# A hybrid encoder step on eight cores: the second norm's factor applied behind the gate, up and down products, and all weight splitting on VectorE

## The chip, the cores and the metric

The kernel runs on one Trainium2 chip, on all 8 of its cores. One launch computes everything; the cores work on the same weights and exchange nothing while they run. The metric is the device time of the slowest core in microseconds, as a median over executions. The engines of a core are TensorE (PE in the rows; PEld is its weight load), VectorE (DVE), ScalarE (ACT), GpSimd (POOL) and SyncE (SP, which here only issues transfers). Each has its own instruction stream, worked off in order; they meet through semaphores.

## The reference, cut to what matters

The program is one layer: an attention and linear-attention stage that gives `mix`, an output projection, and a SwiGLU feed-forward between two norms. What is touched here is the part behind `mix`:

```python
def _rmsnorm(x, g):
    y = x * lax.rsqrt(jnp.mean(jnp.square(x), axis=-1, keepdims=True) + EPS)
    return y * g

def _swiglu(h, w_gate, w_up, w_down):
    return (jax.nn.silu(h @ w_gate) * (h @ w_up)) @ w_down

y = x + mix @ w_out[layer]
y = y + _swiglu(_rmsnorm(y, norm2_g[layer]), w_gate[layer], w_up[layer], w_down[layer])
out = _rmsnorm(y, final_norm_g)
```

The model width is 1024, the feed-forward width 2816. All arithmetic is float32; there are 2080 frames (2048 of the prompt, 32 new ones).

## The kernel before

Three stages run one after the other on each core: `project`, `attend` and `merge_and_ffn`. Only the last one is changed. In it a core owns 260 frames (`OWN`, every eighth one), held transposed: the partitions are 128 features, a row is 260 frames, and 1024 features are 8 such blocks (`KD`).

**Tiles.** A product is cut into tiles, listed in `TILES`: 8 `out` tiles (t = 0 to 7), then 22 pairs of a `gate` and an `up` tile (t = 8 to 51), then 8 pairs of `down` tiles (t = 52 to 67, each pair sums into one bank). A gate, up or out tile has a depth of 8 blocks, a down tile of 11. Float32 precision is reached with split operands: each weight tile and each activation is split into a high part, rounded to the PE's fp32r type, and a low part, the rest. For each block `product` (line 1860) issues three matmuls (high by high, high by low, low by high), so a tile of depth 8 has 24 matmuls, and a down tile 33. In this document **D(t)** is the moment at which tile t's last matmul is done.

**A weight's way.** SP loads tile t into one of 6 raw slots (`load`, line 1697; the slot is free when the low part of tile t - 6 is made). ACT copies the high part (`high_w`, line 1728) into one of 4 split slots, free when D(t - 4) is past. The low part (`subtract_high`, line 1686) is made by POOL for even t and by DVE for odd t. PE waits for it in `product`.

**Out-projection.** `mix` arrives as `mraw` and is split too (ACT line 1744, DVE line 1793). For each out tile DVE adds the residual (line 1800, `added`), ACT squares the sum (line 1739, `square`), and PE adds it over the features with a matmul against ones (`total`, line 1867), one `total` behind the product of the next tile. When the eighth is done ACT takes the root (line 1732), DVE the reciprocal (line 1784, `invert`), and for each of the 8 blocks DVE scales (line 1780), ACT makes the high part (line 1753) and DVE the low part (lines 1807 and 1809). Tile 8, the first gate tile, needs all of these, block by block.

**Rounds.** A round is one gate and up pair. ACT takes the sigmoid of the gate bank (line 1758), DVE multiplies gate bank and sigmoid (line 1812), then that with the up bank (line 1818, `act_in`); ACT and DVE split it into the operand `a2` of the down product (lines 1762 and 1765, then `low_a`, line 1789).

**End.** Each down pair is added to the residual (line 1823), squared (line 1739), summed by a `total`, then comes the root, the reciprocal, 8 scalings (line 1780) and 8 stores, all issued by SP (line 1709).

Of the kernel before, what the change touches and what calls it, by code (L numbers as in the profile page):

```python
# [1632 lines left out]
def merge_and_ffn(nc, d):  # L1633
    with ExitStack() as ctx:  # L1634
# [13 lines left out]
        inv = sb("inv_n", [P, 2, OWN])  # L1648
        sg = sb("sg_n", [P, 2, OWN])
        act_in = sb("act_in", [P, 2, OWN])  # L1650
# [6 lines left out]
        w_hi, w_lo_even, w_lo_odd, tile_done = sem("w_hi_n"), sem("w_lo_even"), sem("w_lo_odd"), sem("tile_done")  # L1657
        m_hi, m_lo, added, squared, totaled, rooted, inverted = (
            sem("m_hi"), sem("m_lo"), sem("added"), sem("squared_n"), sem("totaled_n"), sem("rooted_n"), sem("inverted_n"))
        scaled, h_hi, h_lo = sem("scaled_n"), sem("h_hi_n"), sem("h_lo_n")  # L1660
        sig, silu, a_made, a_hi, a_lo = sem("sig_n"), sem("silu"), sem("a_made"), sem("a_hi"), sem("a_lo")
# [5 lines left out]

        def wait_low(e, t):

            e.wait_ge(w_lo_odd if t % 2 else w_lo_even, t // 2 + 1)  # L1670
# [12 lines left out]
        def subtract_high(e, t):  # L1683
            k = depth(t)
            e.wait_ge(w_hi, t + 1)
            return e.tensor_tensor(wsp[:, t % SPLIT, LO, 0:k], wraw[:, t % RAW, 0:k], wsp[:, t % SPLIT, HI, 0:k].bitcast(F32), ALU.subtract)  # L1686

        @block.sync
        def _(sp):
# [17 lines left out]
            for k in range(KD):  # L1707
# [5 lines left out]
        def _(pool):  # L1713
            pool.memset(ones[:], 1.0).then_inc(filled, 1)
            pool.memset(eps[:], EPS).then_inc(filled, 1)
            for t in range(0, NTILE, 2):
                subtract_high(pool, t).then_inc(w_lo_even, 1)

        @block.scalar
        def _(act):  # L1720
# [13 lines left out]
            def square(i):  # L1734
                k = i % KD
                act.wait_ge(added if i < KD else y_added, k + 1)
                if i >= KD:
                    act.wait_ge(h_lo, KD)
# [263 lines left out]
```

## Time and profile before

| | |
|---|---|
| median of 3 runs | 1126.41 us (1120.55 to 1191.62) |
| the profiled execution, its time | 1125.54 us |
| its span, slowest core (core 7) | 1124.0 us |
| spans of its 8 cores | 1106.4 to 1124.0 us |
| PE, DVE, ACT, POOL busy over the span | 83%, 44%, 32%, 22% |
| `merge_and_ffn` on core 7 | from about 862 us to the end |
| PE busy from 860 to 1124 us | 228.33 of 264 us |
| DVE, ACT, POOL busy there | 139.26, 106.77, 88.20 us |

The span runs from the first to the last instruction of the slowest core; the time of an execution is a little longer. Busy shares are averages over three different stages, so they say little on a change in the last one. The chain of waits, which follows the end of the program back through what released each step, and the timelines of the engines from 862 us on are the views to read; the times in all rows are microseconds from the start of the span of core 7.

### The profile page before, as it was taken

The numbers are of one execution on the slowest core, as the hardware profiler recorded it, in microseconds if no ns is written. First come the engines' busy times: TensorE is split into PE (matmuls) and PEld (weight loads), VectorE is DVE, ScalarE is ACT, GpSimd is POOL, SyncE is SP. The second block draws the span as 40 slices with busy tenths as digits, with TensorE's granted clock in tenths as the row PEclk, the third lists the DMA queues.
The fourth block names the chain that finished last, engine by engine and source line by source line (L and its number), as shares of the span: only waits on it lengthen the run. The fifth ranks groups of instructions, "written<-read, shape, count | busy, mean of one in ns | idle before, by whom it ended". The sixth has DMA issues, their size and how long they took to land. (4 is left out here: it accounts for less than half of the span.)

```text
span 1124.0 us, 16095 instructions; the slowest of 8 cores (1106.4 to 1124.0 us)
## 1 busy us (share of the span) xinstructions
PE 936.1 (83%) x5528; PEld 774.4 (69%) x5528; DVE 498.2 (44%) x798; ACT 355.0 (32%) x580; POOL 244.0 (22%) x117
## 2 busy tenths in 40 slices
PE   0699998999999999704589788988893879999995
PEld 0697686677678678701257576766673869999995
DVE  2831563542640371025665435344412457777422
ACT  2522221401421431120333434233311544444431
POOL 2440021200110120133222122222000414444440
PEclk9999999999999999955686689676665889999998
DMA  9113314213213524198963545620004626556611
GB/s 291 59 31 95 118 58 150 66 68 140 85 68 104 178 76 142 46 224 194 254 176 111 122 102 143 215 48 20 20 1 133 252 83 195 174 183 225 210 54 39
DMA packets 60975, 139.18 MB, mean 124 GB/s; under 512 B 10304, under 2 KB 29520, under 8 KB 55984
## 3 DMA queue, kind: packets, MB, share of 16 engines
q1 hardware_dynamic: 58432, 127.48, 38.0%
q10 hardware_dynamic: 2464, 10.66, 3.0%
q8 instruction: 47, 0.77, 0.3%
q14 instruction: 32, 0.26, 0.1%
HBM read 108.77 MB, written 29.35 MB: 123 GB/s over the span
## 5 line engine op out<-in xcount | busy, mean ns | idle before, releaser
L1860 PE MATMUL ps_ffn<-h,wsp_n 128*128 128x260 f32 x1056 | 130.3, 286 | 4.7 <-DVE h L1807 4.6
L1860 PEld LDWEIGHTS ps_ffn<-h,wsp_n 128*128 128x128 f32 x1056 | 129.6, 190 | 5.9 <-issue 5.8
L697 PE MATMUL ps_project<-h_high,w_high 128*128 128x512 f32 (+2 forms) x320 | 118.7, 371 | 2.0 <-POOL h_low L385 2.0
L1686 POOL TENSOR_TENSOR wsp_n<-wraw_n,wsp_n 128x1024 fp32r<-128x1024 f32 (+1 forms) x34 | 88.0, 2587 | 144.2 <-ACT wsp_n L1728 144.2
L697 PE MATMUL ps_project<-h_high,w_low 128*128 128x512 f32 (+2 forms) x320 | 117.2, 366 | 0.0
L697 PE MATMUL ps_project<-h_low,w_high 128*128 128x512 f32 (+2 forms) x320 | 116.8, 365 | 0.0
L1035 POOL TENSOR_TENSOR kx<-kx,kr 128x1024 f32<-128x1024 f32 (+1 forms) x27 | 61.5, 2283 | 223.9 <-ACT kx L1088 223.9
L697 PE MATMUL ps_project<-w_high,h_high 128*128 128x512 f32 (+1 forms) x272 | 107.1, 394 | 0.0
L385 POOL TENSOR_TENSOR h_low<-x_raw,h_high 128x2048 fp32r<-128x2048 f32 (+2 forms) x10 | 42.5, 4249 | 295.6 <-ACT h_high L425 295.6
L697 PE MATMUL ps_project<-w_low,h_high 128*128 128x512 f32 (+1 forms) x272 | 106.0, 390 | 0.0
L697 PE MATMUL ps_project<-w_high,h_low 128*128 128x512 f32 (+1 forms) x272 | 106.0, 390 | 0.0
L1728 ACT ACTIVATE wsp_n<-wraw_n 128x1024 fp32r<-128x1024 f32 (+1 forms) x68 | 76.9, 1133 | 52.5 <-PE ps_ffn L1860 52.3
L1435 PE MATMUL ps_attend<-ka,qa 128*128 128x512 f32 x48 | 29.7, 619 | 56.9 <-DVE qb L1170 34.3
L697 PEld LDWEIGHTS ps_project<-h_high,w_high 128*128 128x128 f32 x320 | 68.2, 213 | 10.9 <-issue 2.5
L697 PEld LDWEIGHTS ps_project<-h_low,w_high 128*128 128x128 f32 x320 | 68.4, 214 | 8.0
L697 PEld LDWEIGHTS ps_project<-h_high,w_low 128*128 128x128 f32 x320 | 68.0, 213 | 8.1
L1686 DVE TENSOR_TENSOR wsp_n<-wraw_n,wsp_n 128x1024 fp32r<-128x1024 f32 (+1 forms) x34 | 45.6, 1345 | 53.3 <-ACT wsp_n L1728 53.3
L1467 PE MATMUL ps_attend<-pt,va 128*64 128x256 f32 (+15 forms) x256 | 55.7, 362 | 15.9 <-DVE ot L1196 15.9
L1860 PE MATMUL ps_ffn<-a,wsp_n 128*128 128x260 f32 x528 | 65.7, 285 | 0.0
L1860 PEld LDWEIGHTS ps_ffn<-a,wsp_n 128*128 128x128 f32 x528 | 64.3, 188 | 0.4
L697 PEld LDWEIGHTS ps_project<-w_high,h_high 128*128 128x128 f32 (+1 forms) x272 | 49.8, 183 | 17.7 <-issue 6.1
L1789 DVE TENSOR_TENSOR a<-act_in,a 128x260 fp32r<-128x260 f32 x22 | 52.8, 2398 | 18.0 <-ACT a L1762 17.1
(196 smaller groups left out, 1537.7 us busy)
## 6 DMA issues: line engine op xcount, KB each, us to landing
w_raw<-in_w_in SPq DMA_DIRECT2D x24, 512.0 KB, 12.5
wraw_n<-in_w_gate SPq DMA_DIRECT2D x22, 512.0 KB, 3.5
wraw_n<-in_w_up SPq DMA_DIRECT2D x22, 512.0 KB, 5.0
wraw_n<-in_w_down SPq DMA_DIRECT2D x16, 704.0 KB, 4.7
x_raw<-in_x_all ACTq DMA_DIRECT2D x8, 1024.0 KB, 8.9
cache<-in_cache_k SPq DMA_DIRECT2D x8, 1024.0 KB, 13.5
cache<-in_cache_v SPq DMA_DIRECT2D x8, 1024.0 KB, 6.9
out_new_kT<-stage SPq DMA_DIRECT2D x16, 256.0 KB, 3.3
```

What stands on the lines that cost most here:

```text
L385: pool.tensor_tensor(xs_view(i, h_ring[LO]), xs_view(i, x_raw), xs_view(i, h_high).bitcast(F32), ALU.subtract).then_inc(h_lo, 1)
L697: last = pe.matmul(out, lhs, rhs, start=k == 0 and m == 0, stop=k == KD - 1 and m == 2)
L1035: pool.tensor_tensor(x, x, kr[:, b:b + 1, :, 0:n].to_broadcast([P, 2, 2, n]), ALU.mult).then_inc(kx_step, 1)
L1435: pe.matmul(out, qa[:, b, rows], ka[:, b, cols], start=True, stop=False)
L1467: last = pe.matmul(ps[0:HD, B_FO, first:OP], va[:, (h // 2) % 2, key, (h % 2) * HD:(h % 2 + 1) * HD], pt[:, m % 2, base + first:base + OP] ...
L1686: return e.tensor_tensor(wsp[:, t % SPLIT, LO, 0:k], wraw[:, t % RAW, 0:k], wsp[:, t % SPLIT, HI, 0:k].bitcast(F32), ALU.subtract)
L1728: act.activation(wsp[:, t % SPLIT, HI, 0:k], wraw[:, t % RAW, 0:k], ACT.Copy).then_inc(w_hi, 1)
L1789: dve.tensor_tensor(a2[:, LO, n], act_in[:, n % 2], a2[:, HI, n].bitcast(F32), ALU.subtract).then_inc(a_lo, 1)
L1860: last = pe.matmul(bank(t), wsp[:, t % SPLIT, w, k], rhs, start=i == 0 and k == 0 and m == 0, stop=(kind != "down" or i == 1) and k == dep ...
```

## The change

The second norm's factor `inv` (one number for each frame) is no longer multiplied into the operand of gate and up. The operand is now x2 times the weight `g2` alone. The factor is multiplied into the gate bank (`z`, which the sigmoid and the product with it read), and once more into the sum of a down pair, in front of the residual. The up bank is used without it. All low parts of weights are made by DVE, none by POOL. The squares of a norm are summed on DVE into `sq[:, 0]` (`sum_squares`), apart from the last one, so that a norm has two `total` matmuls in place of eight; the ones of the second norm stand behind tile 8. A small activation (`warm`) in front of the down rounds calls the square root once. The 8 stores are issued in turn by SP and ACT.

```diff
         @block.sync
-                    wait_low(sp, t - RAW)
+                    sp.wait_ge(w_lo, t - RAW + 1)
...
-            for k in range(KD):
+            for k in range(0, KD, 2):
                 sp.wait_ge(y_scaled, k + 1)
                 sp.dma_start(d["yT"][k * P:(k + 1) * P, :], y[:, k]).then_inc(y_stored, 16)
         @block.gpsimd
-            for t in range(0, NTILE, 2):
-                subtract_high(pool, t).then_inc(w_lo_even, 1)
         @block.scalar
+            act.wait_ge(c_in, 32)
             for t in range(KD):
                 high_w(t + SPLIT)
+                act.wait_ge(added, t + 1)
+                act.activation(h2[:, HI, t], x2[:, t], ACT.Copy, scale=g2[:, t:t + 1]).then_inc(h_hi, 1)
                 square(t)
             root(0)
-            for k in range(KD):
-                act.wait_ge(scaled, k + 1)
-                act.activation(h2[:, HI, k], sq[:, k], ACT.Copy).then_inc(h_hi, 1)
             for n in range(NF):
-                act.wait_ge(tile_done, gate_tile(n) + 1)
+                act.wait_ge(z_made, n + 1)
                 if n >= 2:
                     act.wait_ge(silu, n - 1)
-                act.activation(sg[:, n % 2], bank(gate_tile(n)), ACT.Sigmoid).then_inc(sig, 1)
-                high_w(gate_tile(n) + SPLIT)
+                act.activation(sg[:, n % 2], zz[:, n % 2], ACT.Sigmoid).then_inc(sig, 1)
                 if n:
                     act.wait_ge(a_made, n)
                     act.activation(a2[:, HI, n - 1], act_in[:, (n - 1) % 2], ACT.Copy).then_inc(a_hi, 1)
+                high_w(gate_tile(n) + SPLIT)
                 high_w(gate_tile(n) + 1 + SPLIT)
...
+            act.activation(warm[:], eps[:], ACT.Sqrt)
             for n in range(KD):
...
             root(1)
+            for k in range(1, KD, 2):
+                act.wait_ge(y_scaled, k + 1)
+                act.dma_start(d["yT"][k * P:(k + 1) * P, :], y[:, k]).then_inc(y_stored, 16)
         @block.vector
+            def sum_squares(i, k):
+                dve.wait_ge(squared, KD * i + k + 1)
+                if k > 1:
+                    dve.wait_ge(sq_sum, (KD - 2) * i + k - 1)
+                dve.tensor_tensor(sq[:, 0], sq[:, 0], sq[:, k], ALU.add).then_inc(sq_sum, 1)
+            def low_h(k):
+                dve.wait_ge(h_hi, k + 1)
+                dve.scalar_tensor_tensor(out=h2[:, LO, k], in0=x2[:, k], scalar=g2[:, k:k + 1], in1=h2[:, HI, k].bitcast(F32),
+                                         op0=ALU.mult, op1=ALU.subtract).then_inc(h_lo, 1)
+            low_w(0)
             for k in range(KD):
                 dve.wait_ge(m_hi, k + 1)
...
             dve.wait_ge(x_in, 16)
+            dve.wait_ge(c_in, 32)
             for t in range(KD):
                 low_w(t + SPLIT)
                 dve.wait_ge(tile_done, t + 1)
                 dve.tensor_tensor(x2[:, t], bank(t), x2[:, t], ALU.add).then_inc(added, 1)
-            dve.wait_ge(c_in, 32)
-            invert(0)
-            for k in range(KD):
-                scale(k, 0, x2, g2, sq).then_inc(scaled, 1)
...
+                if t:
+                    low_h(t - 1)
+                if t > 1:
+                    sum_squares(0, t - 1)
+            low_h(KD - 1)
             for n in range(NF):
+                dve.wait_ge(tile_done, gate_tile(n) + 1)
+                if n == 0:
+                    invert(0)
+                dve.tensor_tensor(zz[:, n % 2], bank(gate_tile(n)), inv[:, 0], ALU.mult).then_inc(z_made, 1)
+                if n:
+                    low_a(n - 1)
                 dve.wait_ge(sig, n + 1)
-                dve.tensor_tensor(sg[:, n % 2], bank(gate_tile(n)), sg[:, n % 2], ALU.mult).then_inc(silu, 1)
-                if n:
-                    low_a(n - 1)
+                dve.wait_ge(z_made, n + 1)
+                dve.tensor_tensor(zz[:, n % 2], zz[:, n % 2], sg[:, n % 2], ALU.mult).then_inc(silu, 1)
+                low_w(gate_tile(n) + SPLIT)
+                dve.wait_ge(silu, n + 1)
+                dve.wait_ge(tile_done, gate_tile(n) + 2)
+                dve.tensor_tensor(act_in[:, n % 2], bank(gate_tile(n) + 1), zz[:, n % 2], ALU.mult).then_inc(a_made, 1)
                 low_w(gate_tile(n) + 1 + SPLIT)
...
             for n in range(KD):
+                low_w(down_tile(n, 0) + SPLIT)
                 low_w(down_tile(n, 1) + SPLIT)
+                if n > 1:
+                    sum_squares(1, n - 1)
                 dve.wait_ge(tile_done, down_tile(n, 1) + 1)
-                dve.tensor_tensor(y[:, n], bank(down_tile(n, 1)), x2[:, n], ALU.add).then_inc(y_added, 1)
+                dve.tensor_tensor(yd[:], bank(down_tile(n, 1)), inv[:, 0], ALU.mult).then_inc(y_down, 1)
+                dve.wait_ge(y_down, n + 1)
+                dve.tensor_tensor(y[:, n], yd[:], x2[:, n], ALU.add).then_inc(y_added, 1)
         @block.tensor
-                    pe.wait_ge(a_made if up else silu, f + 1)
+                    pe.wait_ge(a_made if up else z_made, f + 1)
...
-            for t in range(KD):
-                product(t)
-                if t:
-                    total(0, t - 1)
-            total(0, KD - 1)
-            for t in range(N_GATE, NTILE):
-                product(t)
-                if t >= down_tile(1, 1) and TILES[t][2] == 1:
-                    total(1, TILES[t][1] - 1)
-            total(1, KD - 1)
+            for t in range(N_GATE + 1):
+                product(t)
+            total(0, False)
+            total(0, True)
+            for t in range(N_GATE + 1, NTILE - 1):
+                product(t)
+            total(1, False)
+            product(NTILE - 1)
+            total(1, True)
```

Three places show how the order moves. The first is DVE at the seam between out-projection and first round, before (`x` is the residual sum, `wsp_n` a weight's low part, `sq_n` the scaled operand, `h` its low part):

```order
L1686 TENSOR_TENSOR wsp_n<-wraw_n,wsp_n 128x1024
L1800 TENSOR_TENSOR x<-ps_ffn,x 128x260
L1784 RECIPROCAL inv_n<-rms_n 128x260
L1780 SCALAR_TENSOR_TENSOR sq_n<-x,g,inv_n 128x260 x2
L1807 TENSOR_TENSOR h<-sq_n,h 128x260
L1780 SCALAR_TENSOR_TENSOR sq_n<-x,g,inv_n 128x260
L1807 TENSOR_TENSOR h<-sq_n,h 128x260
```

and with the change, in the line numbers of the changed kernel (L1776 is the low part of a weight, L1788 `low_h`, L1784 `sum_squares`, L1821 `z`), from the last two out tiles on:

```order
L1776 TENSOR_TENSOR wsp_n<-wraw_n,wsp_n 128x1024
L1811 TENSOR_TENSOR x<-ps_ffn,x 128x260
L1788 SCALAR_TENSOR_TENSOR h<-x,g,h 128x260
L1784 TENSOR_TENSOR sq_n<-sq_n 128x260
L1776 TENSOR_TENSOR wsp_n<-wraw_n,wsp_n 128x1024
L1811 TENSOR_TENSOR x<-ps_ffn,x 128x260
L1788 SCALAR_TENSOR_TENSOR h<-x,g,h 128x260
L1784 TENSOR_TENSOR sq_n<-sq_n 128x260
L1788 SCALAR_TENSOR_TENSOR h<-x,g,h 128x260
L1793 RECIPROCAL inv_n<-rms_n 128x260
L1821 TENSOR_TENSOR zz_n<-ps_ffn,inv_n 128x260
```

The split of the operand has moved from behind the reciprocal to behind each residual sum, and each out tile now has four DVE instructions where two tiles had three.

The second place is one round on DVE before (`a` is the low part of `act_in`):

```order
L1812 TENSOR_TENSOR sg_n<-ps_ffn,sg_n 128x260
L1789 TENSOR_TENSOR a<-act_in,a 128x260
L1686 TENSOR_TENSOR wsp_n<-wraw_n,wsp_n 128x1024
L1818 TENSOR_TENSOR act_in<-ps_ffn,sg_n 128x260
L1812 TENSOR_TENSOR sg_n<-ps_ffn,sg_n 128x260
```

and with the change:

```order
L1821 TENSOR_TENSOR zz_n<-ps_ffn,inv_n 128x260
L1798 TENSOR_TENSOR a<-act_in,a 128x260
L1826 TENSOR_TENSOR zz_n<-zz_n,sg_n 128x260
L1776 TENSOR_TENSOR wsp_n<-wraw_n,wsp_n 128x1024
L1830 TENSOR_TENSOR act_in<-ps_ffn,zz_n 128x260
L1776 TENSOR_TENSOR wsp_n<-wraw_n,wsp_n 128x1024
L1821 TENSOR_TENSOR zz_n<-ps_ffn,inv_n 128x260
```

The product `z` is new at the head of the round, and a second low part stands in it.

The third place is PE's whole stream of the stage with the change (L1881 is a product's matmul, L1892 and L1889 a norm's `total`); before, a `total` stood behind every out tile from the second on and behind every down pair from the second on:

```order
L1881 MATMUL ps_ffn<-m,wsp_n 128x260 x192
L1881 MATMUL ps_ffn<-h,wsp_n 128x260 x24
L1892 MATMUL ps_ffn<-sq_n,ones_n 128x260
L1889 MATMUL ps_ffn<-sq_n,ones_n 128x260
L1881 MATMUL ps_ffn<-h,wsp_n 128x260 x1032
L1881 MATMUL ps_ffn<-a,wsp_n 128x260 x495
L1892 MATMUL ps_ffn<-sq_n,ones_n 128x260
L1881 MATMUL ps_ffn<-a,wsp_n 128x260 x33
L1889 MATMUL ps_ffn<-sq_n,ones_n 128x260
```

The two sums of the second norm now follow tile 8, and those of the last norm stand around the last tile.

## Rows read from the trace of the kernel before

**Rows 1.** Chain of waits, in time: start, length, engine, tile, line.

```profile
890.65 1.07 ACT wsp_n L1728
892.96 0.43 DVE x L1800
893.47 0.43 ACT sq_n L1739
894.71 2.89 PE ps_ffn L1860 x24
907.04 0.43 DVE x L1800
909.42 0.49 ACT rms_n L1732
910.00 1.79 DVE inv_n L1784
...
919.05 141.11 PE ps_ffn L1860 x1167
1060.16 0.44 PE ps_ffn L1867 x2
1112.36 1.28 ACT L1732
```

**Rows 2.** Timeline of PE: start, length, instruction, count, idle before and releaser.

```profile
874.72 8.81 PE L1860 MATMUL ps_ffn<-m,wsp_n 128*128 128x260 f32 x48 [20.03 <-DVE m L1793]
908.12 1.20 PE L1867 MATMUL ps_ffn<-sq_n,ones_n 128*128 128x260 f32 x2 [3.04 <-ACT sq_n L1739]
```

**Rows 3.** Stretches: busy per engine, then granted PE clock, DMA share, GB/s.

```profile
908.00:910.00 2.00, 1.20 (x2) 0.50 (x2) 0.01 (x1) 0.48 (x1) 0.00 (x0) 0.50 0.83 262
918.00:920.00 2.00, 1.87 (x14) 1.51 (x13) 0.62 (x2) 0.65 (x2) 0.00 (x0) 1.00 0.00 0
940.00:1050.00 110.00, 110.00 (x913) 110.00 (x912) 83.19 (x76) 52.02 (x75) 45.66 (x19) 1.00 0.61 196
```

**Rows 4.** Timeline of ACT: splits of mix, and the first sigmoid's table load.

```profile
871.69 2.57 ACT L1744 ACTIVATE m<-mraw 128x260 fp32r<-128x260 f32 x8
...
919.73 1.28 ACT L1758 ACT_TABLE_LOAD   x1 [1.35 <-PE ps_ffn L1860]
```

**Rows 5.** Timeline of DVE, from the stage's head to its end.

```profile
872.20 6.93 DVE L1793 TENSOR_TENSOR m<-mraw,m 128x260 fp32r<-128x260 f32 x8 [13.71 <-ACT m L1744]
891.81 1.23 DVE L1686 TENSOR_TENSOR wsp_n<-wraw_n,wsp_n 128x1024 fp32r<-128x1024 f32 x1 [4.44 <-ACT wsp_n L1728]
913.68 0.48 DVE L1780 SCALAR_TENSOR_TENSOR sq_n<-x,g,inv_n 128x260 f32<-128x260 f32 x1
914.08 0.42 DVE L1807 TENSOR_TENSOR h<-sq_n,h 128x260 fp32r<-128x260 f32 x1
...
979.66 2.41 DVE L1789 TENSOR_TENSOR a<-act_in,a 128x260 fp32r<-128x260 f32 x1 [0.97 <-ACT a L1762]
1049.65 0.43 DVE L1789 TENSOR_TENSOR a<-act_in,a 128x260 fp32r<-128x260 f32 x1 [0.89 <-ACT a L1765]
1116.12 3.29 DVE L1780 SCALAR_TENSOR_TENSOR mraw<-mraw,gf,inv_n 128x260 f32<-128x260 f32 x8
```

**Rows 6.** Timeline of POOL: first low part, and one in a round.

```profile
871.93 2.35 POOL L1686 TENSOR_TENSOR wsp_n<-wraw_n,wsp_n 128x1024 fp32r<-128x1024 f32 x1 [9.57 <-ACT wsp_n L1728]
979.39 2.38 POOL L1686 TENSOR_TENSOR wsp_n<-wraw_n,wsp_n 128x1024 fp32r<-128x1024 f32 x1 [3.56 <-ACT wsp_n L1728]
```

**Rows 7.** SP's timeline of issues, and median times to landing (last column).

```profile
866.24 0.49 SPq L1702 DMA_DIRECT2D x<-in_x_own  x1
1116.68 3.90 SPq L1709 DMA_DIRECT2D out_yT<-mraw  x8
x<-in_x_own SPq DMA_DIRECT2D x1, 1040.0 KB, 13.3
out_yT<-mraw SPq DMA_DIRECT2D x8, 130.0 KB, 2.4
```

More of the change, by code:

```diff
@@ L1648, in merge_and_ffn @@
         inv = sb("inv_n", [P, 2, OWN])
+        zz = sb("zz_n", [P, 2, OWN])
         sg = sb("sg_n", [P, 2, OWN])
+        yd = sb("yd_n", [P, OWN])
+        warm = sb("warm_n", [P, 1])
         act_in = sb("act_in", [P, 2, OWN])
@@ L1656, in merge_and_ffn @@
         raw_in = [sem(f"raw_in{i}") for i in range(RAW)]
-        w_hi, w_lo_even, w_lo_odd, tile_done = sem("w_hi_n"), sem("w_lo_even"), sem("w_lo_odd"), sem("tile_done")
+        w_hi, w_lo, tile_done = sem("w_hi_n"), sem("w_lo_n"), sem("tile_done")
         m_hi, m_lo, added, squared, totaled, rooted, inverted = (
             sem("m_hi"), sem("m_lo"), sem("added"), sem("squared_n"), sem("totaled_n"), sem("rooted_n"), sem("inverted_n"))
-        scaled, h_hi, h_lo = sem("scaled_n"), sem("h_hi_n"), sem("h_lo_n")
-        sig, silu, a_made, a_hi, a_lo = sem("sig_n"), sem("silu"), sem("a_made"), sem("a_hi"), sem("a_lo")
+        h_hi, h_lo, sq_sum = sem("h_hi_n"), sem("h_lo_n"), sem("sq_sum")
+        z_made, sig, silu, a_made, a_hi, a_lo, y_down = (
+            sem("z_made"), sem("sig_n"), sem("silu"), sem("a_made"), sem("a_hi"), sem("a_lo"), sem("y_down"))
         y_added, y_scaled, y_stored = sem("y_added"), sem("y_scaled"), d["y_stored"]
@@ L1775, in low_w @@
             def low_w(t):
-                if t % 2 and t < NTILE:
-                    subtract_high(dve, t).then_inc(w_lo_odd, 1)
-            def scale(k, i, src, g, out):
-                return dve.scalar_tensor_tensor(out=out[:, k], in0=src[:, k], scalar=g[:, k:k + 1], in1=inv[:, i], op0=ALU.mult, op1=ALU.mult)
+                if t < NTILE:
+                    k = depth(t)
+                    dve.wait_ge(w_hi, t + 1)
+                    dve.tensor_tensor(wsp[:, t % SPLIT, LO, 0:k], wraw[:, t % RAW, 0:k], wsp[:, t % SPLIT, HI, 0:k].bitcast(F32),
+                                      ALU.subtract).then_inc(w_lo, 1)
+            def sum_squares(i, k):
[7 more added lines that the diff above has]
+                                         op0=ALU.mult, op1=ALU.subtract).then_inc(h_lo, 1)
             def invert(i):
@@ L1793, in _ @@
                 dve.tensor_tensor(m2[:, LO, k], mraw[:, k], m2[:, HI, k].bitcast(F32), ALU.subtract).then_inc(m_lo, 1)
-            for t in range(SPLIT):
+            for t in range(1, SPLIT):
                 low_w(t)
             dve.wait_ge(x_in, 16)
+            dve.wait_ge(c_in, 32)
             for t in range(KD):
@@ L1824, in _ @@
+                dve.tensor_tensor(yd[:], bank(down_tile(n, 1)), inv[:, 0], ALU.mult).then_inc(y_down, 1)
+                dve.wait_ge(y_down, n + 1)
+                dve.tensor_tensor(y[:, n], yd[:], x2[:, n], ALU.add).then_inc(y_added, 1)
             invert(1)
             for k in range(KD):
-                scale(k, 1, y, gf, y).then_inc(y_scaled, 1)
+                dve.scalar_tensor_tensor(out=y[:, k], in0=y[:, k], scalar=gf[:, k:k + 1], in1=inv[:, 1],
+                                         op0=ALU.mult, op1=ALU.mult).then_inc(y_scaled, 1)
@@ L1847, in product @@
                 kind, n, i = TILES[t]
[L1848 removed]
+                pe.wait_ge(w_lo, t + 1)
                 if i == 0:
@@ L1862, in product, with total @@
                 last.then_inc(tile_done, 1)
-            def total(i, k):
-                pe.wait_ge(squared, i * KD + k + 1)
-                last = pe.matmul(ps[:, FBANKS + i, 0:OWN], ones[:], sq[:, k], start=k == 0, stop=k == KD - 1)
-                if k == KD - 1:
-                    last.then_inc(totaled, 1)
-            for t in range(KD):
+            def total(i, last):
+                if last:
+                    pe.wait_ge(squared, KD * (i + 1))
+                    pe.matmul(ps[:, FBANKS + i, 0:OWN], ones[:], sq[:, KD - 1], start=False, stop=True).then_inc(totaled, 1)
+                else:
+                    pe.wait_ge(sq_sum, (KD - 2) * (i + 1))
+                    pe.matmul(ps[:, FBANKS + i, 0:OWN], ones[:], sq[:, 0], start=True, stop=False)
+            for t in range(N_GATE + 1):
                 product(t)
-                if t:
-                    total(0, t - 1)
-            total(0, KD - 1)
-            for t in range(N_GATE, NTILE):
+            total(0, False)
+            total(0, True)
+            for t in range(N_GATE + 1, NTILE - 1):
                 product(t)
-                if t >= down_tile(1, 1) and TILES[t][2] == 1:
-                    total(1, TILES[t][1] - 1)
-            total(1, KD - 1)
+            total(1, False)
+            product(NTILE - 1)
+            total(1, True)
 SCRATCH = {
```

20 lines of the change are left out of this document (3 added, 17 removed).

## The prediction

> **What bounds the kernel now.** I read the chain of waits first. From 919.05 to 1060.16 us it lies on PE alone, 1167 matmuls without a gap, and goes on so to the last down tile, broken only by six `total` pieces like the one of 0.44 us at 1060.16 [rows 1]. The stretches agree: from 940 to 1050 PE is busy all the time at a granted clock of 1.00, the 2.4 GHz level [rows 3]. There nothing that DVE, ACT or POOL do shows in the time, as long as a weight's low part is ready when PE comes to it. Only three places can give time back: the seam between out-projection and first gate tile, the `total` matmuls, and the tail behind the last matmul.
>
> At the seam the eighth residual sum ends at 907.47. Then square, `total`, root, reciprocal, and eight blocks scaled and split follow one another [rows 1, 5]. D(8), the end of the first gate tile, is at 919.65: ACT's wait for it ends there, 0.08 us before the sigmoid's table load at 919.73 [rows 4]. So 12.2 us pass for a tile that takes 2.89 [rows 1].
>
> The out-projection itself is paced by a ring of ACT and DVE. From the high part of a weight at 890.65 to the square's end at 893.90 are 3.25 us: 1.07 (ACT), low part on DVE, residual sum 0.43, square 0.43 [rows 1, 5].
>
> **The change, part by part.** *Head.* The low part of tile 0 took POOL 2.35 us, and DVE's eight splits of mix, which ran beside it, 6.93 us in place of the 2.57 that ACT needs for as many [rows 4 to 6]. On DVE that low part takes 1.15 (from 891.81 to the next instruction at 892.96 [rows 1, 5]), so it ends near 873.0 and the first split at 873.45. PE can start at 873.6 and not 874.7 [rows 2], and D(0), 5.5 us later at the 1.2 GHz level that the first tile has, is near 879.1.
>
> *Out tiles.* ACT's first `high_w` of the ring (tile 4) now waits for the weights `g2` and `gf`, whose transfers are issued behind that of the residual. That one lands 13.3 us after 866.24, at 879.5 [rows 7]. No row shows the two small ones landing; just behind it would be 879.6, and the landing of a whole further 2 us (an estimate, from the 2.4 that the small stores at the end need [rows 7]) 881.5. I take 880.2 as the start of the ring. One turn is then: high part 1.07 and 0.09 to DVE; low part 1.15; residual sum 0.43; 0.08 to ACT; high part of the operand, then the square, each 0.32 (2.57 over 8 in a row [rows 4]). That is 3.46 us a tile. DVE's own work in a turn is less: 1.15 + 0.35 for the sum + 0.40 for `low_h` (a scalar_tensor_tensor's 0.48 less the overlap, 914.08 - 913.68 [rows 5]) + 0.34 for `sum_squares` = 2.24. The eighth residual sum ends at 880.2 + 7 x 3.46 + 2.74 = 907.2: as before (907.47), since the ring is no shorter. PE runs ahead through the out tiles (8 x 2.89 us; the low parts are four tiles ahead) and waits in tile 8.
>
> *Seam.* What follows is short. After 907.2 ACT makes the last high part (907.66) and DVE, behind `low_h` and a sum of squares, the last low part (907.82 to 908.30). PE needs 0.14 and three matmuls: at 1.2 GHz about 0.7, so D(8) = 909.1, 10.5 us earlier than 919.65. Two `total` matmuls now stand behind it, where none did: one took 1.20 with its fill at 1.2 GHz [rows 2], I count 0.55 each, 1.1. The clock costs more: before, 3.04 us of idle time ended with a clock of 0.50 (1.2 GHz), and it was back at 1.00 in 918 to 920 [rows 2, 3]. In tile 8 PE now waits about 2.4 and 3.1 us for the sixth and seventh block. The price lies between nothing and a full tile at half clock, as the first tile shows it: its 24 matmuls end near 880.3, 5.6 us after 874.72, against 2.89, so 2.7 us [rows 1, 2]. I take 1.1, as part of the slow stretch passes in waiting. Seam and head together: 10.5 - 1.1 - 1.1 = **8.3 us**, with bounds of 6.7 (10.5 - 1.1 - 2.7) and 10.0 (no slow clock: `total` 0.88, last three matmuls 0.35 shorter).
>
> *First round.* Root, reciprocal and z now come behind tile 8, but PE does not wait for them: total done 910.2, root 910.8 (0.49), reciprocal 912.7 (1.79), z 913.2, table load 1.28 and a sigmoid of 0.43, like the square, to 915.0 [rows 1, 4], then tile 12's high part to 916.0 and its low part to 917.2. PE comes to tile 12 at D(11), near 914.2 + 2 x 2.89 = 920.0. The cover is 2.8 us; what exceeds it is paid one for one. Nothing for this, and the DMA issues that hang on the low part (tile 18) have until D(14), 14 us later.
>
> *Rounds.* Per round PE needs 2 x 2.89 = 5.78 us. On DVE and ACT, from z's start: z 0.43, 0.08, sigmoid; `a_hi` starts 0.31 behind it, `high_w` 0.31 later still and lasts 1.07 (to 2.20); low part 2.29 to 3.43; `act_in` 0.35; second low part 1.14: the next z could start at 4.92, 0.86 us before PE has its gate tile. `low_a` and the SiLU product lie inside, if `low_a` takes the 0.43 it takes with POOL idle and not the 2.41 it takes while POOL works [rows 5, 6]. The low part for tile g + 4 is ready 3.5 us after D(g) and is wanted at 8.7. So nothing here, and POOL's idleness gives nothing either.
>
> *Down tiles.* Six `total` pieces of 0.44 lay between the down tiles ahead of the last matmul; one is left: 5 x 0.44 = **2.2 us** [rows 1]. DVE's two low parts, sum of squares and two small operations (2 x 1.15 x 11/8 + 0.34 + 2 x 0.43 = 4.4 us) fit into a pair's 66 matmuls (66 x 2.89 / 24 = 7.9).
>
> *Tail.* A second DVE operation stands before the residual: +0.49. The square root's table load, 1.28 on the chain [rows 1], moves to an idle place of ACT. For this load the Trainium skill ("ScalarE: Activation LUTs", section "What ACT_TABLE_LOAD costs") puts a drain of about 1.38 us beside the load, 2.66 us a switch. By that the tail would gain 1.4 us more and the whole 13.4, not 12.0. The trace has nothing but the 1.28 before the root, so the row is used. The 8 stores took one queue 3.90 us from 1116.68, 1.2 us beyond the last scaling (1116.12 + 3.29) [rows 5, 7]; with two queues the last issue begins right after it, -0.7. Together **1.5 us** (bounds 0.8, with the stores no faster, and 2.0).
>
> Sum: 8.3 + 2.2 + 1.5 = 12.0 us. Against the profiled execution's 1125.54 that is **1113.5 us**; the median of the runs shown is 0.9 above that execution. That core was the slowest; the seam, the totals and the tail are alike on all eight, so all move together.
>
> **The rivals.**
> *The seam gives less.* If the ring's turn is longer (a handoff of 0.25 us more at each of three places: 4.2 us), the eighth sum comes at 912.4 and 5.2 us of the gain go: 1118.7. For it: the ring now holds one more ACT instruction that reads a vector of weights, which no row shows. Against it: the turn is built from rows of the same shapes on the same engines.
>
> *DVE becomes the bound of the rounds, and the kernel is slower.* If `low_a` keeps its 2.41 us, the round becomes 2.41 + the rest: DVE's chain from z would run 1.33 + 2.41 to 3.74, SiLU 0.36, low part 1.15, `act_in` 0.35, low part 1.14 = 6.74 us, 0.96 over PE's 5.78. Over 22 rounds that is 21.1 us, less 3.4 of lead that the low parts still have (ready at 5.25, wanted at 8.67): 1113.5 + 17.7 = 1131.2, slower than before. It decides from a round of 5.78 + 12.0 / 22 + 3.4 / 22 = 6.5 us on. For it: 2.41 is what the round shown has. Against it: the operation at 979.66 ends 0.3 us behind POOL's at 981.77, and the one at 1049.65, with POOL idle, takes 0.43 [rows 5, 6]. The Trainium skill ("SBUF — State Buffer", section "SBUF: two separate sides") gives the reason: a DVE instruction with two SBUF inputs and a POOL one that reads SBUF exclude each other for a whole instruction. By that rule the rival falls with POOL's work, and the trace agrees.
>
> *It doesn't do what it says.* The seam's time could come back as a wait in the first round: inverse and table load together exceed the cover of 2.8 us by more than 8 us. 1113.5 + 8.3 = 1121.8. Nothing in the rows is that long.
>
> *A gain of over 2%* (22.5 us) would need the whole 12.2 us of the seam, totals and tail, and 6 us more that no row has; only the spread of executions could bring it.
>
> **How the numbers follow.** Chances: forecast 0.74; less from the seam 0.13; DVE bound 0.05; nothing gained 0.04; more than 2%, 0.04. With the bounds of the seam (6.7 to 10.0), the start of the ring (1.3 later or 1.1 earlier) and the tail, the forecast alone lies between 1110.2 and 1117.1. The executions shown, but for the one at 1191.62, lie between 1120.55 and 1126.41 with the same program, so 5 us go on at the low side: 1105; at the high side the seam's rival is taken in: 1120. About 2% is what a measurement of this kernel can tell from no change; 12 us are 1.1%. So within 2%: forecast, both smaller gains and most of the DVE rival, 0.91; faster 0.05, slower 0.04.
>
> **What would show it.** Right: the chain goes from D(8), 10 us earlier, on PE alone; the eighth residual sum within a microsecond of where it was; tile 9 partly at 1.2 GHz; rounds of 5.78 us with DVE waiting for `tile_done`; `low_a` at 0.43; no table load behind the last `total`. Wrong: PE idle before tiles 12 to 51, a turn of over 3.8 us in the out tiles, or PE starting the stage no earlier. What makes the whole wrong is a PE gap in each round, since it counts 22 times.

## The result, and the profile after

The changed kernel takes 1112.85 us (median of 11 runs, 1109.47 to 1183.25); the kernel before takes 1125.03 in the same runs. The medians differ by 12.2 us. The execution at 1183.25 us had one die at a granted clock of 0.79 to 0.81, and the ratio of the undisturbed runs is 0.990, with a 95% interval of 0.987 to 0.993, or 8 to 14 us. The forecast was 1113.5 us, 12.0 less than the profiled execution before. The profiled execution of the changed kernel took 1112.71 us, its slowest core (now core 5) a span of 1111.0.

On the chips of e1 to e4, f1 to f3 and g1 PE's granted clock stayed between 0.81 and 0.90 in most rounds and the kernel before took 1141 to 1158 us there. Of those runs only pieces ahead of the rounds, rounds that DVE paces, and ratios to the kernel before on the same chip are used; the stage times that their expectations name stay open. e5 to e8 ran once each, with the full clock in the rounds (1115.95, 1121.85, 1126.52 and 1111.16 us, the kernel before 1129.05); from them pieces of the stage are read.

The chain of waits of the changed kernel, core 5, in time (start, length, engine, tile, line; L1776 is a weight's low part, L1811 the residual sum, L1788 `low_h`, L1892 and L1889 the sums of a norm):

```profile
904.01 0.80 issue
904.82 0.42 DVE x L1811
905.24 0.41 DVE h L1788
905.65 0.14 issue
905.78 1.80 PE ps_ffn L1881 x6
907.58 0.87 PE ps_ffn L1892 x2
908.45 0.87 PE ps_ffn L1889 x2
909.31 184.63 PE ps_ffn L1881 x1527
1093.94 0.44 PE ps_ffn L1892 x2
1094.38 3.97 PE ps_ffn L1881 x33
1098.39 0.05 issue
```

Where [rows 1] had 12.2 us between the eighth residual sum and the end of the first gate tile, there are 2.3 now (905.24 to 907.58), then 1.74 for two sums, and from 909.31 on one unbroken piece of 1527 matmuls in place of one of 1167 and six `total` pieces. The stretches show the clock behind the wait in tile 8 (busy time of PE, its weight load, DVE, ACT and POOL, then granted clock, DMA share, GB/s):

```profile
897.00:902.00 5.00, 2.31 (x20) 2.10 (x18) 3.76 (x7) 1.97 (x4) 0.00 (x0) 1.00 0.34 110
906.00:908.00 2.00, 2.00 (x8) 1.81 (x9) 0.44 (x1) 0.16 (x1) 0.00 (x0) 0.50 0.78 258
908.00:910.00 2.00, 2.00 (x9) 1.71 (x8) 0.01 (x1) 0.48 (x1) 0.00 (x0) 0.50 0.00 0
910.00:912.00 2.00, 2.00 (x17) 2.00 (x17) 1.90 (x2) 0.00 (x0) 0.00 (x0) 0.96 0.00 0
930.00:1050.00 120.00, 120.00 (x996) 120.00 (x995) 81.59 (x117) 58.17 (x80) 0.00 (x0) 1.00 0.62 200
```

A round on DVE, from its timeline, answers to [rows 5]: `low_a` (L1798) is back at 0.43, and DVE waits for PE's gate tile (0.52) at the round's head.

```profile
937.11 1.23 DVE L1776 TENSOR_TENSOR wsp_n<-wraw_n,wsp_n 128x1024 fp32r<-128x1024 f32 x1
938.85 0.43 DVE L1821 TENSOR_TENSOR zz_n<-ps_ffn,inv_n 128x260 f32<-128x260 f32 x1 [0.52 <-PE ps_ffn L1881]
940.26 0.43 DVE L1798 TENSOR_TENSOR a<-act_in,a 128x260 fp32r<-128x260 f32 x1 [0.99 <-ACT a L1754]
```

A single time says little about a stage of which each core begins at another moment, so the pieces below are taken from the timelines of all 8 cores and given as medians, in us from ACT's first table load in the stage (the moment the first weight is there). The **stage time** is the last column, up to the last matmul.

| kernel | first product | eighth residual sum ends | first sigmoid | last matmul of the products |
|---|---|---|---|---|
| before | 5.28 | 38.00 | 51.06 | 240.40 |
| changed | 4.17 | 39.20 | 47.63 | 232.48 |

From that last matmul to the end of the last scaling are 9.05 us before and 8.37 after. So the stage's body gives 7.9 us in the middle of the cores, and its tail 0.7, and 0.3 more in the stores (1124.0 - 1119.41 against 1111.0 - 1106.71 from the last scaling to the end). On core 7 before and core 5 after, the slowest, the body gave 10.9 (240.93 to 230.04), and core 5 began the stage 1.1 us sooner (868.30 against 869.43), which no part of the change explains. From the first table load to the end the median core takes 245.0 us in place of 253.9, 9.0 less. Cores differ after the change: four have the eighth sum at 36.9 to 38.1, four at 40.4 to 40.8.

### The profile page after: what moved, and what is told of

Its sections match the earlier page's. It is cut to its first block and busy times, and to the rows that moved or that the text cites. A ratio compares the mean times of both kernels' runs of the same rounds, so it can differ in the third digit from the quotient of the medians.

```text
span 1111.0 us, 16152 instructions; the slowest of 8 cores (1094.3 to 1111.0 us)
## 1 busy us (share of the span) xinstructions
PE 920.9 (83%) x5504; PEld 765.7 (69%) x5504; DVE 507.0 (46%) x866; ACT 355.3 (32%) x581; POOL 156.0 (14%) x83
## 5 line engine op out<-in xcount | busy, mean ns | idle before, releaser
L1881 PE MATMUL ps_ffn<-h,wsp_n 128*128 128x260 f32 x1056 | 130.1, 285 | 5.9 <-DVE h L1788 5.9
L1881 PEld LDWEIGHTS ps_ffn<-h,wsp_n 128*128 128x128 f32 x1056 | 129.2, 190 | 6.5 <-issue 6.2
L1776 DVE TENSOR_TENSOR wsp_n<-wraw_n,wsp_n 128x1024 fp32r<-128x1024 f32 (+1 forms) x68 | 89.5, 1318 | 53.8 <-ACT wsp_n L1721 52.0
L1467 PE MATMUL ps_attend<-pt,va 128*64 128x256 f32 (+15 forms) x256 | 53.2, 349 | 17.2 <-DVE ot L1196 17.2
L1881 PE MATMUL ps_ffn<-a,wsp_n 128*128 128x260 f32 x528 | 64.0, 283 | 0.0
L1881 PEld LDWEIGHTS ps_ffn<-a,wsp_n 128*128 128x128 f32 x528 | 63.7, 188 | 0.1
L541 DVE TENSOR_REDUCE ssum<-x_square 128x256 f32<-128x2048 f32 (+2 forms) x10 | 34.4, 3443 | 57.6 <-ACT x_square L414 57.6
L697 PEld LDWEIGHTS ps_project<-w_high,h_low 128*128 128x128 f32 (+1 forms) x272 | 49.8, 183 | 12.1
## 6 DMA issues: line engine op xcount, KB each, us to landing
w_raw<-in_w_in SPq DMA_DIRECT2D x24, 512.0 KB, 11.8
cache<-in_cache_k SPq DMA_DIRECT2D x8, 1024.0 KB, 12.2
```

Source lines behind the costliest of these rows:

```text
L541: dve.tensor_reduce(ssum[:, i % 2, 0:n], xs_view(i, x_square).rearrange("p k t -> p t k"), AX.X, ALU.add).then_inc(summed, 1)
L697: last = pe.matmul(out, lhs, rhs, start=k == 0 and m == 0, stop=k == KD - 1 and m == 2)
L1467: last = pe.matmul(ps[0:HD, B_FO, first:OP], va[:, (h // 2) % 2, key, (h % 2) * HD:(h % 2 + 1) * HD], pt[:, m % 2, base + first:base + OP] ...
L1776: dve.tensor_tensor(wsp[:, t % SPLIT, LO, 0:k], wraw[:, t % RAW, 0:k], wsp[:, t % SPLIT, HI, 0:k].bitcast(F32), ALU.subtract).then_inc(w_l ...
L1881: last = pe.matmul(bank(t), wsp[:, t % SPLIT, w, k], rhs, start=i == 0 and k == 0 and m == 0, stop=(kind != "down" or i == 1) and k == dep ...
```

## The experiments

**What POOL's part is worth.** Two kernels part the change: the low parts alone on DVE in the kernel before, and the changed kernel with the even ones back on POOL (done twice).

```diff
 # e4, on the kernel before; DVE makes every low part
         @block.gpsimd
-            for t in range(0, NTILE, 2):
-                subtract_high(pool, t).then_inc(w_lo_even, 1)
...
 # e1 and f3, on the changed kernel
         @block.gpsimd
+            for t in range(0, NTILE, 2):
+                subtract_high(pool, t).then_inc(w_lo_even, 1)
         @block.vector  # low_w
-                if t < NTILE:
...
+                if t % 2 and t < NTILE:
...
```

> The kernel before with one part of the change alone: all low parts on DVE, norm and sums as before. Theory: 1.1 us from the head and about 1 us from the out-projection, the seam as before: 237.5 to 239.5 us of stage time (240.4 before), time about 1123. The low_a instructions take 0.43 us and that gives nothing. Rival (the gain comes from DVE freed of POOL): 234 us or less, time about 1115.

> The changed kernel with the even low parts back on POOL. The stage time is counted from ACT's first table load of the stage to the end of the last matmul, as the median of the 8 cores: 240.4 us before, 232.5 us with the change. Theory (the gain is that of the seam, the norm sums and the tail; what POOL does is beside the path): the head loses 1.1 us (PE starts 5.3 us behind the table load in place of 4.2), low parts are late nowhere, and the ring of ACT and DVE in the out-projection is shorter on every second tile, so the stage takes 229 to 234.5 us. Rival (the gain comes from DVE freed of POOL): the stage goes back to 238 us or more, with gaps of PE in the rounds.

> The changed kernel with the even low parts back on POOL, again. Theory: the head loses 1.1 us, every second turn of the out-projection is free of DVE's low part, the rounds keep their 5.79 us although one low part a round takes 2.5 us in place of 1.2 on DVE: stage time 227 us, 5 us less than with the change, ratio to before 0.986. Rival (POOL in the way of DVE makes the rounds longer than PE needs): over 233 us, ratio 0.991 or more.

| kernel | first product | eighth sum | first sigmoid |
|---|---|---|---|
| e4, low parts alone | 4.17 | 37.65 | 50.73 |
| e1, even ones on POOL | 5.28 | 35.13 | 42.31 |
| f3, the same again | 5.28 | 35.28 | 42.81 |

Alone, the move gives 0.3 us at the first sigmoid, less than the 1.1 it gives at the first product. e4's median is 1155.07 against 1158.47 for the kernel before, a ratio of 0.997 without an interval; its theory, 1123 of 1126 us, is 0.997, its rival, 1115 us, 0.990. Taken back, it makes the rounds begin about 5 us sooner than in the changed kernel, although the head is 1.1 us longer. So the gain is the seam's, and the move to DVE costs some 5 us there. DVE's timeline of e1 (core 5; L1678 is the low part, L1818 the residual sum) shows why: only every second tile has a low part on DVE, and two residual sums follow within 1.1 us.

```profile
906.24 1.22 DVE L1678 TENSOR_TENSOR wsp_n<-wraw_n,wsp_n 128x1024 fp32r<-128x1024 f32 x1 [3.03 <-ACT wsp_n L1731]
907.38 0.42 DVE L1818 TENSOR_TENSOR x<-ps_ffn,x 128x260 f32<-128x260 f32 x1
...
908.46 0.42 DVE L1818 TENSOR_TENSOR x<-ps_ffn,x 128x260 f32<-128x260 f32 x1
```

In the rounds one low part on DVE takes 2.56 us beside POOL. PE goes on without a gap, at a clock of 0.81 to 0.90. Where DVE runs free, a round takes it 5.78 us (DVE of f3, core 0; L1828 is z):

```profile
922.04 0.42 DVE L1828 TENSOR_TENSOR zz_n<-ps_ffn,inv_n 128x260 f32<-128x260 f32 x1
925.34 2.56 DVE L1678 TENSOR_TENSOR wsp_n<-wraw_n,wsp_n 128x1024 fp32r<-128x1024 f32 x1 [0.53 <-ACT wsp_n L1731]
927.82 0.41 DVE L1828 TENSOR_TENSOR zz_n<-ps_ffn,inv_n 128x260 f32<-128x260 f32 x1
```

That is all of the 5.79 us that PE needs at the full clock, where the changed kernel has 4.97. So in the rounds the move to DVE buys cover of 0.8 us a round, and whether PE would wait at the full clock with the even tiles on POOL is not shown, nor are 227 us of stage time. e1's ratio is 0.985 without an interval (1140.61 against 1158.47), f3's 0.988 (0.978 to 0.998), where 0.986 were expected.

**What paces the out-projection.** One line of DVE's loop moves:

```diff
             for t in range(KD):
-                low_w(t + SPLIT)
                 dve.wait_ge(tile_done, t + 1)
                 dve.tensor_tensor(x2[:, t], bank(t), x2[:, t], ALU.add).then_inc(added, 1)
                 if t:
                     low_h(t - 1)
                 if t > 1:
                     sum_squares(0, t - 1)
+                low_w(t + SPLIT)
```

> The changed kernel with one line of DVE's out-projection moved: the residual sum of tile t no longer stands behind the low part of tile t + 4. Theory (the ring high part, low part, residual sum, high part of the operand, square sets the seam, 3.54 us a tile): the ring is cut, the out tiles run at PE's 2.89 us, the eighth sum is 0.5 us behind the eighth tile, D(8) some 6 us earlier, and without the idle time PE keeps its 2.4 GHz level: 8 us in all, stage time 224.5 us, time near 1105. Rival (the seam is set by the start of the ring, when the residual and the vectors land): no more than 2 us.

> The changed kernel with the residual sum of tile t ahead of the low part of tile t + 4 on DVE, again, beside the other two. Theory: eighth residual sum some 7 us earlier than with the change, PE without a gap of over 0.5 us from the first product to the last, stage time 224.5 us, ratio to before 0.983. Rival (what the seam gains comes back as a wait for the first round's table load and low parts): 228 or more, with a gap of PE before tile 12.

The eighth sum ends at 31.48 and 31.33 (39.20 with the change), the first sigmoid starts at 40.08 and 39.82 (47.63). That is 7.6 and 7.8 us sooner at the first sigmoid, where 8 us in all were expected, even at a clock of 0.81 to 1.00 in most of the out tiles. PE's timeline of f2 (core 7) has 0.23 us of idle time in tile 8, where the changed kernel had two gaps of 2.9:

```profile
878.03 26.64 PE L1881 MATMUL ps_ffn<-m,wsp_n 128*128 128x260 f32 x192 [21.45 <-DVE m L1803]
904.50 2.97 PE L1881 MATMUL ps_ffn<-h,wsp_n 128*128 128x260 f32 x21
907.70 0.66 PE L1881 MATMUL ps_ffn<-h,wsp_n 128*128 128x260 f32 x3 [0.23 <-DVE h L1788]
```

So the turns of the ring set the seam. With the sum first, what DVE and ACT lose at the start they make up behind PE: on cores 6 and 7 of f2 ACT's ring begins at 12.8 and 12.6, on core 0 at 9.8, and the eighth sum ends at 31.4, 31.3 and 30.7. No core has a gap of PE before tile 12, so that rival is not seen, though at a clock below 1.00 PE comes to that tile later. The medians are 1143.37 against 1158.47 and 1132.88 against 1149.22 for the kernel before, ratios of 0.987 and 0.986 without an interval, where f2 expected 0.983. With this line the rounds begin sooner than with the change; by how much the whole time is shorter, at full clock, stays open.

**When the ring starts.** The two norm vectors are issued by ACT at the head.

```diff
-            sp.dma_start(g2[:], d["norm2_g"]).then_inc(c_in, 16)
-            sp.dma_start(gf[:], d["final_norm_g"]).then_inc(c_in, 16)
         @block.scalar
+            act.dma_start(g2[:], d["norm2_g"]).then_inc(c_in, 16)
+            act.dma_start(gf[:], d["final_norm_g"]).then_inc(c_in, 16)
             act.wait_ge(filled, 2)
```

> The changed kernel with the two weight vectors of the norms issued by ACT at the head of the stage, and not by SP behind the residual. Theory: on the cores where ACT waited 5.4 to 5.7 us for them the ring starts up to 2.2 us earlier (then the residual's landing holds DVE), on the others not at all: the median stage time falls by about 1 us to 231.5. Rival (the ring starts with D(0), the vectors are no wait of their own): 232.5, as it was.

The first sigmoid comes at 46.13, 1.5 us sooner, the eighth sum at 37.70 and on no core behind 38.6. The late cores of the changed kernel are gone. The residual still lands late on four cores of e3, 11.0 to 11.8 us from the first table load (9.3 to 10.0 on the others), much as on the four late cores of the changed kernel (11.6 to 12.1, on the others 8.9 to 10.0). But the eighth sum of these cores is now only 1.0 us behind that of the others (medians 38.2 and 37.1), where it was 3.2 (40.6 and 37.4). e3's ratio is 0.989 without an interval (1145.67 against 1158.47). ACT's timeline of the changed kernel shows the wait, on core 3 and on core 5 (the vectors land behind the residual by 1.1 us there and by 0.6 here):

```profile
876.05 1.06 ACT L1721 ACTIVATE wsp_n<-wraw_n 128x1024 fp32r<-128x1024 f32 x1 [5.59 <-DMA gf<-in_final_norm_g]
877.75 1.06 ACT L1721 ACTIVATE wsp_n<-wraw_n 128x1024 fp32r<-128x1024 f32 x1 [1.77 <-DMA gf<-in_final_norm_g]
```

**The clock at the seam.** 40 matmuls that nobody reads fill the two gaps of tile 8.

```diff
                     if t == N_GATE:
+                        if k in (5, 6):
+                            for _ in range(20):
+                                pe.matmul(ps[:, FBANKS + 1, 0:OWN], wsp[:, t % SPLIT, HI, 0], h2[:, HI, 0], start=True, stop=True)
                         pe.wait_ge(h_lo, k + 1)
```

> The changed kernel with 40 matmuls whose sums nobody reads, 20 in each of the two gaps of tile 8 (2.9 us each), so that PE does not stand idle there. Theory (the gaps cost clock): the granted clock stays at 1.00 from tile 8 on; the last six matmuls of tile 8 take 0.7 instead of 1.8 us, the two sums 0.88 instead of 1.74, tile 9 loses its slow start of 0.6 us: 2.4 us in all, stage time 230.1 us. Rival (the slow clock is hidden in the wait): 232.5.

The granted clock is 1.00 throughout, and the last three matmuls and the two sums run at the 2.4 GHz level (PE's timeline, core 5, L1884 products, L1895 and L1892 sums):

```profile
906.47 0.60 PE L1884 MATMUL ps_ffn<-h,wsp_n 128*128 128x260 f32 x3 [0.20 <-DVE h L1788]
906.91 0.60 PE L1895 MATMUL ps_ffn<-sq_n,ones_n 128*128 128x260 f32 x2
907.35 0.60 PE L1892 MATMUL ps_ffn<-sq_n,ones_n 128*128 128x260 f32 x2
907.59 17.63 PE L1884 MATMUL ps_ffn<-h,wsp_n 128*128 128x260 f32 x143
```

From the eighth sum to the reciprocal 4.75 us become 3.49, and from the first sigmoid to the last matmul the median of 184.9 (cores from 184.2 to 185.5) becomes 184.2 on all eight. The two differences, 1.25 and 0.7, are 1.95 us, a little under the 2.4 expected; stage time is 230.68, where 230.1 were expected and 232.5 by the rival.

**PE's clock at the head.** 24, then 36 matmuls of ones run ahead of the first product, both with the sum first (f1 also with the vectors early).

```diff
             pe.wait_ge(filled, 2)
+            for i in range(36):            # f1: 24, without the wait
+                if i == 24:
+                    pe.wait_ge(raw_in[0], 16)
+                pe.matmul(ps[:, FBANKS + 1, 0:P], ones[:], ones[:], start=True, stop=True)
```

> The changed kernel with three edits: DVE's residual sum ahead of the low part of tile t + 4, the norm vectors issued by ACT at the head, and 24 matmuls of ones against ones, read by nobody, ahead of the first product, while PE waits for the first weight. Theory: the first tile, 5.5 us at 1.2 GHz, takes 2.9 at 2.4 GHz; the seam gives 8 us as in the kernel with the sum first alone; the vectors give nothing more, since DVE and ACT catch up with PE behind the first tile. Stage time (ACT's first table load to the last matmul) 222 us against 232.5 with the change and 240.4 before; ratio to before 0.981. Rival (the clock falls again in the 1 to 3 us between the last of the 24 and the first product): 224.5, as without them.

> The changed kernel with DVE's residual sum ahead of the low part of tile t + 4, and 36 matmuls of ones against ones, read by nobody, ahead of the first product: 24 at the stage's head and 12 when the first weight has landed, so that PE stands idle for 2 us at most before the first product (3.4 to 5.5 us in the kernel with 24). Theory: the first tile runs at 2.4 GHz throughout and takes 2.9 us in place of 5.5; the seam gives 7.5 us as in the two runs with the sum first. Stage time (ACT's first table load to the last matmul) 222 us where PE's clock is granted in full, against 232.5 with the change; ratio to before 0.982. Rivals: the first tile starts at 1.2 GHz all the same, 224.5 us; or the clock is not what paces the first tile (DVE's eight low parts of mix are), then D(0) comes no earlier.

f1 brings the first sigmoid to 39.18, 0.6 us before f2's. On six of its cores PE stands idle for 3.4 to 7.2 us ahead of the first product, and the first tile takes 4.4 to 5.5 us at a granted clock of 0.51 to 0.68; on the two where it was 2.3 and 2.4 us, the clock is 1.00 and the tile takes 3.1. So on most cores the clock falls, as f1's rival has it. g1 has the first sigmoid at 38.42. On all its cores the first tile takes 3.1 us, but on six the second then waits for a low part (PE's timeline, core 0; the trace has two records for each matmul of ones, so x24 are the last 12):

```profile
869.78 2.92 PE L1855 MATMUL ps_ffn<-ones_n 128*128 128x128 f32 x24 [1.04 <-DMA wraw_n<-in_w_out]
873.89 3.11 PE L1885 MATMUL ps_ffn<-m,wsp_n 128*128 128x260 f32 x24 [1.19 <-DVE m L1803]
877.40 7.90 PE L1885 MATMUL ps_ffn<-m,wsp_n 128*128 128x260 f32 x61 [0.41 <-DVE wsp_n L1776]
```

So 1.4 us of the 2.5 expected come through. The medians are 1135.04 (kernel before 1149.22) and 1126.40 (1141.48), ratios of 0.988 and 0.987 without an interval, where 0.981 and 0.982 were expected. Like those of e2 and f2, these ratios do not set a kernel apart from the change with its 0.990 (0.987 to 0.993).

**The sums and the tail.** One kernel puts the last norm's eight sums back on PE, one drops the small square root.

```diff
 # e5
-            total(1, False)
-            product(NTILE - 1)
-            total(1, True)
...
+                if t >= down_tile(1, 1) and TILES[t][2] == 1:
+                    total_of(TILES[t][1] - 1)
+            total_of(KD - 1)
 # e6
-            act.activation(warm[:], eps[:], ACT.Sqrt)
```

> The changed kernel with the last norm's eight sums over the features back on PE, one behind each down pair from the second on; the second norm's stay as changed. Theory: five matmul pairs of 0.44 us more before the last product, stage time 232.5 + 2.2 = 234.7 us, tail unchanged. Rival (PE waits for the squares there, or the matmuls hide in the stream): 232.5 us, or over 236.

> The changed kernel without the small square root ahead of the down rounds, so that its table is loaded behind the last sum. From the end of the last matmul of the products to the end of the last scaling are 8.37 us with the change and 9.05 before. Theory: 1.28 us more, 9.65. By the Trainium skill (ScalarE: Activation LUTs, section What ACT_TABLE_LOAD costs) the load comes with a drain of about 1.38 us, which would make it 11.0. The stage time up to the last matmul stays at 232.5.

In e5 the quickest cores need 186.4 us from the first sigmoid to the last matmul against 184.2 with the change: the 2.2 us expected. The medians differ by 1.6, with cores spread over 1.2 us in both; the stage time of 233.39 is blurred by the late cores. In e6 the tail is 9.65 us, 1.28 over 8.37: the table load alone, since the next activation starts 0.01 us behind it (ACT's timeline, core 4):

```profile
1108.82 1.28 ACT L1725 ACT_TABLE_LOAD   x1 [0.90 <-PE ps_ffn L1888]
1110.11 0.48 ACT L1725 ACTIVATE rms_n<-ps_ffn,eps_n 128x260 f32<-128x260 f32 x1
```

The Trainium skill ("ScalarE: Activation LUTs", section "What ACT_TABLE_LOAD costs") counts some 1.38 us of drain beside the load; with ACT idle for 0.90 us ahead of it, this run shows none. Nor does the changed kernel in front of the down rounds, where ACT was busy until 0.02 us before the load (core 5):

```profile
1036.68 0.42 ACT L1758 ACTIVATE a<-act_in 128x260 fp32r<-128x260 f32 x1 [0.76 <-DVE act_in L1830]
1037.12 1.28 ACT L1759 ACT_TABLE_LOAD   x1
1038.42 0.20 ACT L1759 ACTIVATE warm_n<-eps_n 128x1 f32<-128x1 f32 x1
```

**DVE's cover in the rounds.** A DVE instruction of 128x1024 is added in each round.

```diff
                 low_w(gate_tile(n) + SPLIT)
+                dve.tensor_tensor(spare[:], m2[:, HI, :, 0:P].bitcast(F32), m2[:, LO, :, 0:P].bitcast(F32), ALU.add)
                 dve.wait_ge(silu, n + 1)
```

> The changed kernel with one more DVE instruction of 128x1024 in each of the 22 rounds, behind the first low part; what it writes is not read. In the second and third round, where DVE runs free, a round took 4.97 us against PE's 5.79, so the cover is 0.82 us. Theory: with 1.14 more a round takes 6.1, 0.3 over PE's, of which 3.4 us of lead are used up first: 22 x 0.3 - 3.4 = 3.5 us, stage time 236 us. Rival (DVE stands beside the path with more room than that): 232.5; or each microsecond counts from the first: 22 x 1.14 = 25 us.

The stage takes 242.07 us, 9.6 more and not 3.5. The round is as expected: DVE starts z at 947.40 and 953.51, 6.11 us apart. From the first sigmoid to the last gate and up matmul the median is 125.0 us against 121.0 with the change: 4.0 more, near the 3.5. The first sigmoid is 0.8 us later in this execution (48.42). What the expectation left out is seen where the rounds hand over to the down product (PE's timeline, core 2):

```profile
1006.38 36.43 PE L1883 MATMUL ps_ffn<-h,wsp_n 128*128 128x260 f32 x288 [0.26 <-issue]
1043.75 7.81 PE L1883 MATMUL ps_ffn<-a,wsp_n 128*128 128x260 f32 x63 [0.93 <-DVE wsp_n L1777]
1054.10 6.09 PE L1883 MATMUL ps_ffn<-a,wsp_n 128*128 128x260 f32 x36 [2.54 <-DVE a L1799]
```

Once DVE is behind, the first down pair waits for a low part (0.93) and for the last `low_a` (2.54), and behind the second wait the granted clock of this core is 0.57 from 1054 to 1058 us. From the last gate and up matmul to the last down matmul the median is 69.0 us against 63.9, 5.1 more. So the cover is the 0.8 us a round that the rows gave, the lead of 3.4 us was about right, and what goes beyond is paid a second time at the handover.

## Why the prediction was right, and where a term was off

The time, the direction and the likeliest case came as forecast: 1113.5 against 1112.85. That the two lie within 0.7 us is in part luck. The forecast gave all eight cores 12.0 us; the median core's stage got 9.0. The time is that of the slowest core, which before and after were different ones, and core 5, the one after, began its stage 1.1 us sooner than core 7 before and was the quickest of the eight in it. Of the steps:

- **Head, 1.1 us.** 5.28 to 4.17 us on every core, as worked out.
- **Ring.** One turn was put at 3.46 us and takes 3.54 (883.60 to 887.13, the residual sums of two tiles). ACT's high part with a vector as scale takes 0.52 us and holds ACT for 0.42, where 0.32 were counted. The rival with a turn of 4.2 us falls.
- **Start of the ring: the step that missed.** It was put at 880.2, 18.1 us behind SP's first transfer of the stage, at most 19.4, and alike on all cores. Core 5 has 18.0 (859.75 to 877.75); core 3 has 22.8 (853.27 to 876.05). "The eighth residual sum within a microsecond of where it was" holds, to 0.1 us, on the early cores (36.9 to 38.1, before 36.9 to 38.0), not on the four late ones (40.4 to 40.8), and so "all move together" does not hold either: the seam and the sums, 10.5 us up to the last matmul, came in full on the slowest core (10.9), in the median core they were 7.9. Had a late core been the slowest, the time would have been some 3 us more, still in the range. The cause is the landing of the residual and of the vectors behind it. The 13.3 us that [rows 7] give for the residual are those of one core: on the eight cores it takes 12.1 to 16.6 us in the kernel before and 11.9 to 16.8 with the change, and the vectors come 0.6 to 1.6 us later. Before, the first `high_w` of the ring waited for none of this. The early vectors (e3) show that the ring's wait for them makes up some 2 of the 3.2 us by which the late cores are late; the rest goes with the residual.
- **Seam.** From the eighth sum to D(9) 7.0 us were counted: 1.9 to D(8), 1.1 for two sums, 1.1 for the clock and a tile of 2.89. Core 5 has 7.4: 2.3 to D(8), 1.74 for the sums, and 3.3 for tile 9; the median core has 7.7. With the gaps filled it is 5.7 on every core, so the slow clock costs 1.7 us on core 5 and 1.0 to 2.5 on the others. The forecast has 1.7 us for it too (1.1, with 0.35 in the last three matmuls and 0.22 in the sums); the 0.4 us that it is short lie in the steps to D(8), which take 1.9 at the full clock where it had 1.55. On core 5 the eighth sum was 0.8 us earlier than counted (36.9 against 37.8 behind the first table load), which made up for it: that too is luck.
- **First round and rounds.** No gap of PE behind tile 9, so nothing comes back as a wait in the first round. DVE running free takes 4.97 us a round (917.76 to 922.68 and 927.65 for z), 4.92 were counted. `low_a` takes 0.43, so the rival in which DVE becomes the bound falls with its 2.41, as [rows 5, 6] said.
- **Sums of the last norm, 2.2 us.** Confirmed by e5's quickest cores.
- **Tail, 1.5 us.** 0.68 to the last scaling (0.79 counted) and 0.3 in the stores, where 0.7 were counted: the last issue now ends 0.4 us behind the last scaling (1107.12; before 1.2), but the end comes 4.3 us behind it (before 4.6). The cores differ by as much among themselves (4.3 to 4.6 before, 3.9 to 4.4 after), so a gain in the stores is not shown.

What the prediction did not ask was whether each part of the change is good on its own. It gave the move of the low parts 1.1 us at the head and nothing else; in the changed kernel it costs about 5 us at the seam, since DVE's low part stands ahead of the residual sum in every turn, and gives 0.8 us of cover in each round. The prediction had the ring with this low part in it, and read from it only that the eighth sum would not come earlier.

## What to carry to other kernels

Where a chain is cut, ask what paces the instruction at its head: the seam here shrank from 12.2 us to 2.3, and the same loop still held 7.6 us more up to the first sigmoid, which one line moved on DVE gave. An engine that serves two chains in order should first do what the next engine waits for, then what is needed four tiles later. A small transfer behind a large one on the same queue is a wait of its own once something early depends on it. A landing time read from one core is not that of all: look at every core before a sum says that all move together.

## What the runs showed of the hardware

A 128x260 activation that copies with a vector as scale holds ACT for 0.42 us, without one for 0.32. A square root's table load cost 1.28 us on the path and nothing beside it. Behind the two gaps of tile 8 PE's granted clock was 0.50 from 906 to 910 us, with PE busy throughout, and matmuls that nobody reads, put into those gaps, gave back 1.95 us; no row shows a cost of theirs. And the same load of 1040 KB landed 11.9 us after its issue on one core and 16.8 us on another, in one execution of one program.
